# Scan: keys times values and the bonus are issued before the transposes of the decayed keys

**Trace summary.** One profiled execution on the slowest core, in us unless ns is written; L12 is line 12 of the kernel. 1 busy time (PEld: TensorE's weight loads), 2 busy tenths in 40 slices (PEclk: granted clock), 3 DMA queues, 4 the chain that ended last, 5 costly groups with the idle time before them and its releaser, 6 DMA issues. The chain is left out here.

```text
span 4441.0 us, 79710 instructions
## 1 busy us (share of the span) xinstructions
PE 3932.1 (89%) x33254; PEld 3253.1 (73%) x33254; DVE 2673.8 (60%) x4551; ACT 1721.3 (39%) x3043; POOL 356.0 (8%) x443
## 2 busy tenths in 40 slices
PE   6998888997899998799578999979999587999997
PEld 5887665876786776587466877778888466888885
DVE  3246748884675654898455114668787644565656
ACT  3127525773464542577446212233232122222222
POOL 0000101210000000121000000033333000000000
PEclk9999998998999999899789999979999798999998
DMA  3111339993000013999300311000000230111111
GB/s 106 43 53 42 116 147 350 395 349 97 13 2 1 1 73 123 353 392 381 133 21 10 106 48 48 25 10 3 3 4 3 101 114 29 57 39 57 38 48 43
DMA packets 169825, 441.98 MB, mean 100 GB/s; under 512 B 25236, under 2 KB 79388, under 8 KB 144892
## 3 DMA queue, kind: packets, MB, share of 16 engines
q1 hardware_dynamic: 160252, 403.32, 23.9%
q0 software_dynamic: 9216, 33.56, 3.0%
HBM read 383.27 MB, written 53.48 MB: 98 GB/s over the span
## 5 line engine op out<-in xcount | busy, mean ns | idle before, releaser
L583 PE MATMUL psum<-weight_parts,h_parts 128*128 128x512 f32 (+2 forms) x2880 | 601.6, 371 | 25.7 <-DVE h_parts L781 16.1
L583 PEld LDWEIGHTS psum<-weight_parts,h_parts 128*128 128x128 f32 x2880 | 508.6, 192 | 113.2 <-DVE h_parts L781 18.0
L1882 DVE TENSOR_TENSOR weight_parts<-weights_raw,weight_parts 128x2048 fp32r<-128x2048 f32 x192 | 431.7, 2289 | 68.0 <-ACT weight_parts L1851 66.7
L1851 ACT ACTIVATE weight_parts<-weights_raw 128x2048 fp32r<-128x2048 f32 x192 | 360.5, 1919 | 94.4 <-DMA weights_raw<-in_moe_w_up 43.7
L1788 PE MATMUL psum<-weight_parts,picked_parts 128*128 128x512 f32 x1536 | 363.8, 396 | 9.7 <-DVE picked_parts L1869 9.6
L2354 PE MATMUL psum<-h_parts,up_parts 128*128 128x512 f32 x1536 | 355.3, 392 | 11.0 <-DVE up_parts L2429 11.0
L2370 PE MATMUL psum<-down_parts,hidden_parts 128*128 128x512 f32 x1536 | 353.5, 391 | 6.7 <-DVE down_parts L2434 6.7
L2354 PEld LDWEIGHTS psum<-h_parts,up_parts 128*128 128x128 f32 x1536 | 291.4, 190 | 72.6 <-DVE up_parts L2429 11.8
L1788 PEld LDWEIGHTS psum<-weight_parts,picked_parts 128*128 128x128 f32 x1536 | 290.3, 191 | 73.6 <-DVE picked_parts L1869 13.3
L2370 PEld LDWEIGHTS psum<-down_parts,hidden_parts 128*128 128x128 f32 x1536 | 290.2, 189 | 67.6 <-DVE down_parts L2434 7.1
L766 DVE TENSOR_TENSOR weight_parts<-weights_raw,weight_parts 128x512 fp32r<-128x512 f32 (+4 forms) x78 | 102.7, 1349 | 384.0 <-ACT weight_parts L652 384.0
(11 more groups left out here) (482 smaller groups left out, 7116.3 us busy)
## 6 DMA issues: line engine op xcount, KB each, us to landing
weights_raw<-in_moe_w_gate SPq DMA_DIRECT2D x64, 1024.0 KB, 13.7
weights_raw<-in_moe_w_up SPq DMA_DIRECT2D x64, 1024.0 KB, 13.9
weights_raw<-in_moe_w_down SPq DMA_DIRECT2D x64, 1024.0 KB, 12.6
w_ada<-in_w_ada SPq DMA_DIRECT2D x12, 2048.0 KB, 9.0
up_raw<-in_w_mlp_up SPq DMA_DIRECT2D x16, 1024.0 KB, 7.3
down_raw<-in_w_mlp_down SPq DMA_DIRECT2D x16, 1024.0 KB, 5.1
weights_raw<-in_even_w_in SPq DMA_DIRECT2D x10, 1024.0 KB, 5.1
weights_raw<-in_w_in SPq DMA_DIRECT2D x10, 1024.0 KB, 5.7
```

Source lines behind the costliest of these rows:

```text
L583: last = pe.matmul(ps[:, t, 0:width(n)], cols[:, i, KP * h + k, t * P:(t + 1) * P], part[:, n % 2, j, k, 0:width(n)], start=(h == 0 and m ...
L1851: act.activation(part[:, n % PART_SLOTS, 0], raw[:, n % RAW_SLOTS], ACT.Copy).then_inc(high, 1)
L1882: dve.tensor_tensor(part[:, n % PART_SLOTS, 1], raw[:, n % RAW_SLOTS], part[:, n % PART_SLOTS, 0].bitcast(F32), ALU.subtract).then_inc(low, 1)
```

**Old kernel.**

| what | us |
|---|---|
| runs of the kernel | 4439.97, 4449.15, 4463.14 |
| span of the profiled execution (its own time on the page) | 4441.0 |
| PE busy, share of the span | 3932.1 (89%) |
| DVE busy, share of the span | 2673.8 (60%) |
| ACT busy, share of the span | 1721.3 (39%) |
| POOL busy, share of the span | 356.0 (8%) |
| the scan's pair products (L2858), first to last start | 2900.1 to 3415.0 |
| PE, DVE, ACT, POOL busy from 3100 to 3150 us | 46.40, 40.02, 14.93, 18.46 |

**Computes.**

```python
def wkv7_scan(S0, r, decay, kk, b, k, v, reverse, emit):
    def step(S, inp):
        r_t, w_t, kk_t, b_t, k_t, v_t = inp
        sa = jnp.einsum('bhvk,bhk->bhv', S, -kk_t)
        S = S * w_t[:, :, None, :] + sa[..., None] * b_t[:, :, None, :] + v_t[..., None] * k_t[:, :, None, :]
        y = jnp.einsum('bhvk,bhk->bhv', S, r_t) if emit else None
        return S, y
...
def rwkv_output(y, r, v, hg, dirs, gate_g2, r_k, lnx_w, lnx_b):
    ...
    k_sum = dirs[0][2] + dirs[1][2]
    bonus = jnp.sum(r * k_sum * r_k.astype(jnp.float32), axis=-1, keepdims=True) * v
    out = (yn.reshape(B, L, RWKV_WIDTH) * lnx_w + lnx_b + bonus.reshape(B, L, RWKV_WIDTH)).astype(hg.dtype)
```

**Patch.** The products of keys and values (L2874) are issued ahead of the transposes (L2869). The bonus product (L2959) moves from the end of a tile to between these two, into four further columns of the bank of the keys times values. One ScalarE copy, 260 wide in place of 256, takes both out of PSUM, into a tile laid out so that the four columns fall on the first of the state's, and VectorE adds the bonus from SBUF at level 3 of the inversion, where before it added it from PSUM ahead of the output rows. ScalarE's order of copies stays as it was.

```diff
@@ -2701,8 +2701,8 @@
         b.X = c.at("below_diagonal", H + 6, [P, 4, 32])
         b.XW = c.at("below_diagonal_wide", WIDE + n, [P, 4, 64])
         b.tm = c.at("b_and_k_rows", H + 6.5, [P, 2, 256])
-        b.LKV = c.at("L_k_v", H + 8.5, [P, 4, 64])
-        b.Z = c.at("a_state", H + 9.5, [P, 4, 64])
+        LZ = c.at("L_k_v_and_a_state", H + 8.5, [P, 8, 64])
+        b.LKV, b.Z, b.LB = LZ[:, 0:4], LZ[:, 4:8], LZ[:].rearrange("p h n -> p (h n)")
         b.U = b.LKV
         b.S = c.at("state", H + 10.5, [P, 3, 2, 64])
         b.SG = c.at("state_decayed", H + 12, [P, 2, 64])
@@ -2811,7 +2811,7 @@
     second_half = lambda d: slice(32 - 32 * d, 64 - 32 * d)
     names = ("lora_done", "tanh_done", "log_ready", "running_ready", "exps_ready", "key_scaled", "key_ready", "scaled",
              "ends_scaled", "pairs_done", "pairs_masked", "bk_turned", "bk_copied", "lkv_done", "lkv_copied",
-             "mt_ready", "m_ready", "x_done", "x_masked", "x_wide_cleared", "m_done", "a_state_done", "z_ready",
+             "bonus_added", "mt_ready", "m_ready", "x_done", "x_masked", "x_wide_cleared", "m_done", "a_state_done", "z_ready",
              "u_done", "u_ready", "decayed", "s_done", "state_ready", "y_started", "y_done", "tile_done", "state_cleared")
     both = [f"{n}_{i}" for i in range(4) for n in names]
     with stage(nc, "dve_step", "lora_loaded", "tables_loaded", *both) as (
@@ -2861,20 +2861,24 @@
                     last.then_inc(s["pairs_done"], 1)
                     yield
                     yield
-                    pe.wait_ge(s["ends_scaled"], i + 1)
                     pe.wait_ge(s["pairs_masked"], i + 1)
-                    for n, src in enumerate((b.bb, b.kb)):
-                        for jj in (0, 1):
-                            col = n * 256 + jj * P
-                            last = pe.transpose(ps[:, A, col:col + P], src[:, jj], c.ident[:])
-                    last.then_inc(s["bk_turned"], 1)
                     for par, jj in HEADS:
                         h = 4 * g + 2 * jj + par
                         for cc, C in CH:
                             last = pe.matmul(ps[C, B, slot(par, jj) * 64:(slot(par, jj) + 1) * 64],
                                              b.LL[C, par, 1, jj, 0, :], v_rows(C, t, slice(h * 64, h * 64 + 64)),
                                              start=True, stop=True)
+                    pe.wait_ge(s["ends_scaled"], i + 1)
+                    if emit:
+                        for jj in (0, 1):
+                            last = pe.matmul(ps[:, B, 256:260], b.rk[:, jj], rks[:, 2 * g + jj, 4 * g:4 * g + 4],
+                                             start=(jj == 0), stop=(jj == 1))
                     last.then_inc(s["lkv_done"], 1)
+                    for n, src in enumerate((b.bb, b.kb)):
+                        for jj in (0, 1):
+                            col = n * 256 + jj * P
+                            last = pe.transpose(ps[:, A, col:col + P], src[:, jj], c.ident[:])
+                    last.then_inc(s["bk_turned"], 1)
                     yield
                     pe.wait_ge(s["bk_copied"], i + 1)
                     for level in range(5):
@@ -2953,11 +2957,9 @@
                                     out = ps[C, A + par, 128 + jj * 64:128 + (jj + 1) * 64]
                                     pe.matmul(out, b.LL[C, par, 0, jj, 1, :], b.U[C, slot(par, jj)],
                                               start=False, stop=False)
-                                    pe.matmul(out, b.LL[C, par, 1, jj, 1, :], v_rows(C, t, slice(h * 64, h * 64 + 64)),
-                                              start=False, stop=(jj == 1))
-                        for jj in (0, 1):
-                            last = pe.matmul(ps[:, A, 384:388], b.rk[:, jj], rks[:, 2 * g + jj, 4 * g:4 * g + 4],
-                                             start=(jj == 0), stop=(jj == 1))
+                                    last = pe.matmul(out, b.LL[C, par, 1, jj, 1, :],
+                                                     v_rows(C, t, slice(h * 64, h * 64 + 64)),
+                                                     start=False, stop=(jj == 1))
                         last.then_inc(s["y_done"], 1)
                     yield
 
@@ -2989,7 +2991,9 @@
                     act.activation(b.tm[:].rearrange("p a b -> p (a b)"), ps[:, A, :], ACT.Copy)\
                        .then_inc(s["bk_copied"], 1)
                     act.wait_ge(s["lkv_done"], i + 1)
-                    act.activation(flat(b.LKV), ps[:, B, 0:256], ACT.Copy, scale=-1.0).then_inc(s["lkv_copied"], 1)
+                    width = 260 if t >= 2 else 256
+                    act.activation(b.LB[:, 0:width], ps[:, B, 0:width], ACT.Copy, scale=-1.0)\
+                       .then_inc(s["lkv_copied"], 1)
                     for _ in range(11):
                         yield
                     for q, cc in enumerate((0, 1) if d == 0 else (1, 0)):
@@ -3100,6 +3104,11 @@
                         below = b.X[:] if level < 4 else b.XW[:, :, first_half(d)]
                         dve.tensor_tensor(below, ps[:, A, 0:128].rearrange("p (h n) -> p h n", h=4),
                                           wide(mask.levels[:, level]), ALU.mult).then_inc(s["x_masked"], 1)
+                        if emit and level == 3:
+                            bonus = sc[:, t - 2, 4 * g:4 * g + 4]
+                            dve.wait_ge(s["lkv_copied"], i + 1)
+                            dve.tensor_tensor(bonus, bonus, b.LB[:, 256:260], ALU.subtract)\
+                               .then_inc(s["bonus_added"], 1)
                         yield
                         dve.wait_ge(s["m_done"], n + 1)
                         if level == 4:
@@ -3135,9 +3144,8 @@
                         row = t - 2
                         out = y[:, row, 256 * g:256 * g + 256].rearrange("p (j a e) -> p a j e", a=2, e=64)
                         tile_y = ps[:, A:A + 2, 128:256].rearrange("p a (j e) -> p a j e", e=64)
-                        bonus = sc[:, row, 4 * g:4 * g + 4]
                         dve.wait_ge(s["y_done"], sum(1 for x in tiles_of[d][:i + 1] if x >= 2))
-                        step(dve.tensor_tensor(bonus, bonus, ps[:, A, 384:388], ALU.add))
+                        dve.wait_ge(s["bonus_added"], sum(1 for x in tiles_of[d][:i + 1] if x >= 2))
                         if i < tiles_of[1 - d].index(t):
                             dve.tensor_copy(out, tile_y).then_inc(s["tile_done"], 1)
                         else:
```

**Effect.** About level: a run takes 0.36% less time than it did.

The changed kernel takes 4429.68 us (median of 20 runs, 4422.35 to 4450.23) where the kernel before took 4448.27 us (20 runs, 4438.26 to 4463.14). The ratio is 0.9964, with a 95% interval from 0.9954 to 0.9974: some 16 us less, between 12 and 20.

What follows compares the result with a forecast made beforehand. PE bounds each scan turn up to the masks, DVE from the running log; 0.2 us PE gain less 0.1 us ScalarE loss, over 32 turns, saves 3 to 4 us, indistinguishable from 4445 us, range 4430 to 4461 us.

Steps and rivals of the forecast that it cites:

- PE sets the time in the first part of the turn: PE almost gapless until the masks of level 3 and level 0; time saved there counts unless L3065 is held up.
- The gain is in switching between shapes: On PE in the scan's turns: what is saved is switching between operand shapes, with the bonus a full-array excursion between 64x64 products.
- The PE gain of 0.2 us in a turn: PE in each of the 32 emitting turns: moving the bonus beside the transposes was to save 0.2 us.
- What the bonus still costs beside the transposes: PE between transposes and keys times values: the moved bonus still needs its loads, some 0.4 us by estimate.
- the gap of 0.17 us in front of keys times values: Keys-times-values loads stand idle 0.17 us behind the transposes on PE; this was to go over to the lora in part.
- A loss of 0.1 us by late copies on ScalarE: Both copies before the lora's tanh, about 0.3 us later relative to PE; less 0.2 us slack, 0.1 us lost.
- The bonus addition on DVE mostly free: The 0.16 us addition, moved to level 3, mostly falls into PE's 0.47 us wait for the state behind L3065.
- A change within 0.5%: Whole kernel time: the case of faster or slower by no more than 0.5%, given chance 0.80.
- A shift of the granted clock: Whole kernel: could move the time by as much as the strongest way to slower, 12 us.

**Why the prediction had the mechanism right and the gain too small.**

**The main cause.** The change gained 16 us (ratio 0.9964, interval 0.9954 to 0.9974) because the bonus product no longer stands alone between products of another shape on PE. At a granted clock of 1.00 an emitting turn of the scan (from one running log to the next, in a tile with output rows) fell from 13.12 us to 12.72 us (a quarter of four turns in a row: 52.46 and 50.89 us), and 32 of them give 12.5 us. The remaining 3 us lie within the interval. With the bonus moved and the old order of transposes and keys times values put back, the kernel still gained 14 us (ratio 0.9969) and 0.36 us a turn. With the order alone changed it gained nothing that the time shows (ratio 1.0000). The product itself costs 0.71 us of a turn at the end of the tile, where it stood, and 0.43 us beside the transposes, which have its shape (the turn with it less the turn with it left out, in the kernel before and in the change).

**PE sets the time in the first part of the turn: right.** The prediction held that time saved on PE ahead of the lora counts in full, unless the running log is held up. With the bonus product left out of the kernel before, PE's stretch from the output products to the next product fell by 0.74 us, the turn by 0.71 us and the time by 26 us (ratio 0.9942).

**The gain is in switching between shapes: right.** When the two halves of the product were issued in the kernel before in two places among 64x64 products, not in one, the turn grew by 0.23 us at the same number of products. The order alone, which has one change of shape fewer, took 0.11 us off a turn. So one change came to 0.11 to 0.18 us of the turn: 0.23 us over two, 0.11 us over one, and 0.36 us over two when the bonus moved in the old order. It isn't a fixed price: once the bonus stood beside the transposes, the new order, again one change fewer, took off only 0.04 us (51.03 and 50.89 us for four turns). The Trainium skill, TensorEngine Tiling (Array Packing), section Tiling Modes, says that changing the tiling mode, and not just the tile, drains TensorE. The trace agrees as far as it shows: behind the transposes the next loads of another shape stand 0.17 us in "issue", in the kernel before at keys times values and in the changed one at the lora. The drain itself stands in no row.

**The PE gain of 0.2 us in a turn: the step that failed.** The gain measured 0.41 us in the weight loads of one turn and 0.39 us in the mean of four. The term that was too small is what the bonus costs where it stood: I took it to be as long as the row of its weight loads, 0.52 us, and it was 0.74 us. From the start of the output products to the start of the product behind the bonus it is 1.67 us, without the bonus 0.93 us. The bonus's first load starts 1.13 us behind the start of the output products, 0.20 us later than the next product does where no bonus stands between. No row marks these 0.20 us as idle. From that load to the next product it is 0.54 us, so PE's wait behind the last load was in the row already: with the transposes next, the same four loads take 0.36 us from start to start.

The other two terms were about right. What the bonus still costs beside the transposes was put at 0.4 us, and it was 0.45 us in the loads and 0.43 us in the turn. For the gap of 0.17 us in front of keys times values, which was to go over to the lora in part, the sum leaves some 0.08 us of gain (0.2 less 0.12). The gap went over whole, but the new order still saves 0.12 us in the loads (1.84 us before, 1.72 us in the new order without the bonus).

**A loss of 0.1 us by late copies on ScalarE: not there.** The prediction let the two PSUM copies in front of the lora's tanh hold it back by 0.3 us, and with it the running log by 0.1 us. The tanh came 0.10 us later relative to the lora (0.87 us, 0.77 before), and the running log not at all (2.49 us both times), as 0.10 us lies within the 0.2 us of slack that the prediction had read between the two. Summing durations was the mistake: in the changed kernel the second copy starts 0.49 us after the first, which lasts 0.60 us, and the tanh 0.27 us after the second, which lasts 0.38 us.

**The bonus addition on DVE mostly free: right, but not by the wait named.** It was to fall into PE's wait for the state behind the running log, and that wait hardly changed (0.47 us before, 0.46 us after). The addition, 0.15 us at level 3 of the inversion, lies ahead of the running log, where DVE had waited 0.17 us for PE before the second of two level masks; that mask still starts 2.28 us behind the lora. Leaving the addition out of the kernel before changed nothing (ratio 1.0001, turn unchanged), since DVE then waits the longer for PE: ahead of the inverse's next addition 20.1 us in all in place of 14.6 us.

**The sum.** With 0.39 us in place of 0.1 us a turn, the same sum over 32 turns is 12.5 us in place of 3 to 4 us. The prediction saw no change that could be told from the spread of the times, and here it failed: the interval of the ratio, 0.9954 to 0.9974, lies wholly below 1. A change within 0.5% was its likeliest case, and 0.36% is within it. But the measured 4429.68 us lies 0.3 us below the stated range, 4430 to 4461 us; taken by the ratio from the 4449.15 us that the prediction started from it is 4433 us, just inside. Both errors, the stay too short and the loss on ScalarE that wasn't there, made the gain too small. A shift of the granted clock was named as a risk. It made the profiled execution after (4442.9 us, clock 0.936) longer than the one before (4441.0 us, clock 0.940), but the medians show the gain all the same: twelve of the twenty runs after had a mean clock of 0.941 or 0.942.

**What to carry to other kernels.**

Price a small product on TensorE from the start of its predecessor to the start of its successor, and not by the length of its own loads; the waits at a change of shape don't appear as its time. Put products of one shape side by side, so that few changes are paid: here a four-column product cost 0.71 us alone among 64x64 products and 0.43 us beside the transposes, which have its shape. Where single executions differ in granted clock, compare a repeating unit at full clock, and not the spans.

**What was unexpected of the hardware.**

- A change of TensorE's product shape, between 64x64, 128x128 and 32x128, cost 0.04 to 0.18 us of the turn, by what stands beside it, though loads within a shape follow each other every 0.03 us (32 of the output products in 0.93 us).
- ScalarE starts its next instruction before the last one's recorded end: in the changed kernel the copy of 512 columns lasts 0.60 us, but the one behind it started 0.49 us after its start.
- A small rearrangement of PE's work came with a large shift in clock: issuing the bonus in two places in place of one cost 7 us by its turns, but the median rose by 28 us, as seven of twelve runs had a mean granted clock of 0.926 to 0.935. What brought the clock down stays open.
